# Which comes first on VectorE at a stage border: the first tile's low parts or the second tile's weighted product

### What does this kernel compute?

```python
def rms_norm(x, w):
    xf = x.astype(jnp.float32)
    y = xf * lax.rsqrt(jnp.mean(xf * xf, axis=-1, keepdims=True) + NORM_EPS)
    return (y * w.astype(jnp.float32)).astype(x.dtype)
...
    for l in range(DEPTH):                      # DEPTH = 2
        h = swiglu(rms_norm(x, norm_pre[l, 0]), ffn1_gate[l], ffn1_up[l], ffn1_down[l])
        x = x + 0.5 * rms_norm(h, norm_post[l, 0])
        h = parallel_head_groups(rms_norm(x, norm_pre[l, 1]), cos, sin, w_in[l], ...)
        x = x + rms_norm(h, norm_post[l, 1])
        h = memory_cross_attention(rms_norm(x, norm_pre[l, 2]), rms_norm(mem, mem_norm[l]), ...)
        x = x + rms_norm(h, norm_post[l, 2])
        h = swiglu(rms_norm(x, norm_pre[l, 3]), ffn2_gate[l], ffn2_up[l], ffn2_down[l])
        x = x + 0.5 * rms_norm(h, norm_post[l, 3])
...
    # second block: one more mixer (mixer2) and a squared-ReLU MLP, each in the same frame
```

### What was edited?

In VectorE's program for a border, the call that makes the first tile's low parts (or, where plain columns follow, copies half of them) stands ahead of the product of the second tile's first half with its norm's weights. Before, it stood behind. The instructions, their number and their operands are the same.

```diff
@@ def residual_vector(e, r, gain, following, clear=()):
             gain_vector(e, r, 0, 0, gain)
             sum_vector(e, r, 0, gain, following)
-            gain_vector(e, r, 1, 0, gain)
             if following is not None:
                 keep_vector(e, r, 0, following)
+            gain_vector(e, r, 1, 0, gain)
             sum_vector(e, r, 1, gain, following)
```

### Where does the old version spend its time?

How to read it: one execution, slowest core, us unless ns; L and a number is a source line. 1 busy time by engine, 2 the same in 40 slices (tenths; PEclk the granted TensorE clock), 3 DMA queues, 4 the chain that set the end, 5 groups by cost and what they waited for, 6 DMA issues and landing times.

```text
span 1878.5 us, 27219 instructions
## 1 busy us (share of the span) xinstructions
PE 1820.8 (97%) x11562; PEld 1592.1 (85%) x11562; DVE 1123.8 (60%) x1576; ACT 902.7 (48%) x1330; POOL 241.0 (13%) x207
## 2 busy tenths in 40 slices
PE   6999999999999999999999999999999999999998
PEld 5888899998788888888899999688888888758887
DVE  4677585443577666765775554557665342547665
ACT  5557564351455454545575352355454235125443
POOL 0000017331000000000014542000000022210000
PEclk9999999999999999999999999999999999789999
DMA  9564543323536654765353423426655531126551
GB/s 333 202 202 137 157 160 88 91 69 122 202 106 222 198 181 157 245 196 186 114 176 94 116 65 124 156 97 232 199 181 168 168 111 47 35 67 223 193 187 61
DMA packets 210818, 284.90 MB, mean 152 GB/s; under 512 B 7896, under 2 KB 186249, under 8 KB 210569
## 3 DMA queue, kind: packets, MB, share of 16 engines
q1 hardware_dynamic: 210697, 283.15, 46.9%
HBM read 282.09 MB, written 1.05 MB: 151 GB/s over the span
## 4 chain that ended last, share of the span: by engine, by line
PE 87%; DVE 6%; ACT 3%; issue 1%; POOL 1%; DMA 1%; SPq 0%; DVEq 0%; POOLq 0%; ACTq 0%
PE psum L978 18%; PE psum L491 12%; PE psum L493 12%; PE psum L492 12%; PE psum L980 8%; PE psum L1399 3%; PE psum L1453 3%; PE psum L1383 3%; PE psum L1488 3%; DVE weights_lo L435 2%; PE psum L1388 1%; PE psum L977 1%; ACT weights_hi L428 1%; PE psum L1467 1%; PE psum L1229 1%
## 5 line engine op out<-in xcount | busy, mean ns | idle before, releaser
L978 PE MATMUL psum<-x_hi_lo,weights_hi 128*128 128x512 f32 x1504 | 526.4, 398 | 1.4 <-DVE arena L1121 1.4
L435 DVE TENSOR_TENSOR weights_lo<-weight_ring,weights_hi 128x2048 fp32r<-128x2048 f32 x192 | 434.1, 2290 | 143.8 <-ACT weights_hi L428 143.7
L428 ACT CAST weights_hi<-weight_ring 128x2048 fp32r<-128x2048 f32 x192 | 359.6, 1906 | 28.7 <-DVE xnT L2887 11.8
L980 PE MATMUL psum<-x_hi_lo,weights_lo 128*128 128x256 f32 x1316 | 369.2, 281 | 0.0
L978 PEld LDWEIGHTS psum<-x_hi_lo,weights_hi 128*128 128x128 f32 x1504 | 273.9, 188 | 55.2 <-DVE arena L1121 2.4
L980 PEld LDWEIGHTS psum<-x_hi_lo,weights_lo 128*128 128x128 f32 x1316 | 248.6, 189 | 7.4
L984 ACT COPY arena<-psum 128x256 f32<-128x256 f32 x188 | 69.4, 373 | 274.7 <-PE psum L978 274.1
L491 PE MATMUL psum<-weights_hi,h_hi_lo 128*128 128x512 f32 x480 | 187.9, 391 | 1.6 <-DVE h_hi_lo L3047 1.1
L493 PE MATMUL psum<-weights_hi,h_hi_lo 128*128 128x512 f32 x480 | 186.9, 389 | 0.0
L492 PE MATMUL psum<-weights_lo,h_hi_lo 128*128 128x512 f32 x480 | 186.8, 389 | 0.0
L492 PE MATMUL psum<-weights_lo,x_hi_lo 128*128 128x256 f32 (+1 forms) x544 | 161.6, 297 | 0.0
(11 more groups left out here) (485 smaller groups left out, 3436.9 us busy)
## 6 DMA issues: line engine op xcount, KB each, us to landing
weight_ring<-in_ffn_gate SPq DMA_DIRECT2D x44, 1024.0 KB, 5.5
weight_ring<-in_ffn_up SPq DMA_DIRECT2D x44, 1024.0 KB, 5.4
weight_ring<-in_ffn_down SPq DMA_DIRECT2D x44, 1024.0 KB, 5.0
weight_ring<-in_w_in SPq DMA_DIRECT2D x44, 1024.0 KB, 5.7
weight_ring<-in_mlp_w SPq DMA_DIRECT2D x32, 1024.0 KB, 5.4
weight_ring<-in_w_out SPq DMA_DIRECT2D x12, 1024.0 KB, 5.0
weight_ring<-in_xattn_k SPq DMA_DIRECT2D x8, 1024.0 KB, 5.3
weight_ring<-in_xattn_v SPq DMA_DIRECT2D x8, 1024.0 KB, 5.4
```

Source lines behind the costliest of these rows:

```text
L428: e.op.copy(hi_of(key), ring_t[:, slot_of(key), :]).then_inc(hi_cut.step(key), 1)
L435: e.op.tensor_tensor(w_lo[:, slot_of(key), :], ring_t[:, slot_of(key), :], hi_of(key).bitcast(F32), SUB).then_inc(lo_cut.step(key), 1)
L978: m = T.matmul(psum[:, b, :], part(0, k), flat(x_hl[:, k]), start=k == 0, stop=k == KD - 1)
L980: T.matmul(psum[:, b, 256:512], part(1, k), x_hl[:, k, 0, :], start=False, stop=False)
```

### How long did it take before?

| | |
|---|---|
| median of 3 runs | 1880.09 us (1874.53 to 1880.2) |
| profiled execution | 1880.26 us, span 1878.5 us |
| TensorE busy | 1820.8 us, 97% |
| VectorE busy | 1123.8 us, 60% |
| ScalarE busy | 902.7 us, 48% |
| chain that ended last | PE 87%, DVE 6%, ACT 3% |
| low parts of the columns, L673 | 36 instructions, 23.2 us |
| weighted product, L631 | 40 instructions, 27.4 us; idle before it 45.5 us, for L588 |

### Did it help?

Run time stayed within half a per cent, down by 0.25%.

| | before | after |
|---|---|---|
| median, 15 runs each | 1879.02 us (1873.83 to 1880.2) | 1873.63 us (1867.21 to 1876.36) |
| profiled execution, span | 1880.26 us, 1878.5 us | 1873.15 us, 1871.4 us |
| TensorE busy | 1820.8 us | 1820.6 us |
| chain that ended last | PE 87%, DVE 6%, ACT 3% | PE 87%, DVE 6%, ACT 3% |

The ratio is 0.9975, 95% interval 0.9965 to 0.9985: 0.25% faster, 4.7 us with 2.8 to 6.6 by that interval (the two medians are 5.4 us apart). The predicted 1873.1 us is 0.5 us off the median.

A forecast was written before the change was run, and what follows sets the result against it. TensorE, busy 97% of the span, was taken as the bound; 5.4, 1.8 and 0.5 us made 7.7, less about 0.7 lost: 1880.1 - 7 = 1873.1 us, 8 times in 10 between 1868.5 and 1878.

The forecast's parts named there:

- That the order alone held TensorE: Border after the first ffn1: VectorE stands behind the second tile's square and product; the swap removes nearly all of TensorE's 1.33 us wait.
- That it is the low parts, not the second tile freed of them: At borders the next stage's first product needs the first tile's low parts; about 8.1 us of waiting over eight borders.
- the six borders: Borders that leave the factor out: low parts fit in VectorE's idle time before the product, 5.4 us back in all.
- That the second tile sets the gain after ffn1: Two borders after ffn1: the second tile's mean comes about 0.9 us earlier and sets the gain, 1.8 us for both.
- The border after the second ffn2: The border that copies plain columns: perhaps 0.5 us gained.
- The 0.7 us that were to be lost later: Where the next stage waits for weights or for VectorE: about 0.7 us of the 7.7 us sum lost.
- The slower side: Nine borders: the later product delays the second tile's chain by up to 0.3 us, 2.7 us, to 1882.8 us.

### Why was the prediction right, and where its terms were off?

**The main cause.** TensorE begins each stage with the first tile's columns and waited for their low parts, which VectorE made only after a product that stood in the queue for a square of ScalarE. With the low parts ahead of that product, TensorE's waits for them fell from 9 (11.5 us) to the one at the start (3.4 us), and TensorE is 6.9 us earlier over the nine borders between stages.

**What the times say of it.** The ratio, 0.9975 (4.7 us, 2.8 to 6.6 by its interval), gives less than 6.9 us. Executions of one program differ by how long TensorE ran at the lower granted clock: of two of the kernel before, the one of 1880.26 us has a stretch of 13.70 us at 0.50 in the second block's mixer that the one of 1873.91 us has not, and it costs 6.4 us. Two with nearly the same mean granted clock, the changed kernel's fastest, 1867.21 us at 0.993, and the kernel before's 1873.91 us at 0.994, are 6.7 us apart. The changed kernel's 15 runs lie at 0.988 to 0.993; 19 runs of the kernel before lie at 0.988 to 0.994, 9 of them at 0.994. Whether the change brings more of the lower clock, no run shows.

**What was luck.** The gain was put at 7 us, above the interval of the measured one (2.8 to 6.6 us), and the likeliest outcome was put at over 0.3% faster (0.64), where 0.25% was measured. The half microsecond between the predicted and the measured time says little: the prediction started from 1880.1 us, the median of three runs, where 15 runs gave 1879.02 and 19 others 1874.75 us. And 7 us is so near the 6.9 us of the trace because two errors cancel, as told below.

**That the order alone held TensorE.** The prediction read, at the border after the first ffn1 (the feed-forward sublayer that opens a layer), that the low parts' input was ready before the product (210.48 us) began, and that the low parts came after it. The Trainium skill, "TensorE: Matmul & The Clock Gate", section "Architectural detail: the array is 16× 32×32, not 1× 128×128", says that VectorE works strictly in the order in which its instructions were queued; the trace agrees, as the low parts started at 211.09 us, behind the product, though their first high part was done at about 209.4 us (208.79 us and 0.59 us for one), 1.7 us earlier. Right: TensorE's start went from 211.91 to 210.96 us, and its wait from 1.33 to 0.06 us.

**That it is the low parts, not the second tile freed of them.** The change does both. At the six borders where a tile is turned (transposed by TensorE) ahead of the multiplication with its root, TensorE waits for no turn of the second tile, before or after the change; what they give is there at the first product already (0.90 us after the first mixer, 0.87 us behind the turn). Putting the low parts later still, behind the second tile's mean and both its products, took 1897.55 us, ratio 1.0105, with 21.6 us of waiting for the low parts, the 3.4 us of the start among them. There, counted from the product ahead of them, the second tile's mean came 0.58 us earlier than in the kernel before and its sum with the residual 0.48 us later (border after the first mixer). Putting only the first half's low part ahead took all waits away at eight borders, and gave 6.0 of the 6.9 us.

**That the second tile sets the gain after ffn1.** Predicted 0.9 us and not 1.33 at these two borders, as TensorE waits again for the second tile's turn. Measured 0.93 and 0.94: the product starts 1.27 us earlier, and behind the turn 0.34 us of it is gone, most of it by a longer wait there (1.11 in place of 0.80 us at the first). With the second half's low part left in the second tile's way, they gave 0.59 and 0.60.

**Terms that were off.** The six borders were put at 0.9 us each, 5.4 us, from the one border that was read (0.96 us of waiting). They gave 0.87, 0.74, 0.75, 0.87, 0.70 and 0.90, 4.8 us, since some waits were 0.82 us and 0.06 us stays. The border after the second ffn2, where VectorE copies plain columns in place of low parts, was put at 0.5 us and gave 0.25: its first product came 0.79 us earlier, but the second tile's mean waits there for ScalarE's square, 0.66 us in the changed kernel, and its turn gave the rest back. VectorE's timeline there, in the changed kernel:

```profile
1458.76 0.22 DVE L637 SCALAR_TENSOR_TENSOR inv_rms<-ssq,out_floor 128x1 f32<-128x1 f32 x1 [0.66 <-ACT unread_squares L588]
```

The 0.7 us that were to be lost later, where a stage waits for weights or VectorE, is the step that failed. The two first traces seem to show it (0.84 and 0.85 us of new waiting for the low parts of weights in the two mixers, 0.54 us less twice just ahead), but a second profile of the kernel before has the same. Against that profile nothing that the change moved was lost there; the sum came out by luck, because the overestimates at the borders (0.6 and 0.25 us) are about as large as the loss that was not there.

**The slower side.** It was to come from the second tile being delayed by up to 0.3 us at nine borders. After the first ffn1 the opposite held: its mean started at 211.66 and not 212.28 us, although the high parts ahead of it came 0.31 us later in that profile (209.10 in place of 208.79 us).

### What carries over to other kernels?

On an engine that works in order, look at each instruction that waits and ask what stands behind it with its input ready and a busier engine waiting for its result; a swap there needs no new work. Take the gain per place from the second wait as well as the first: here 1.33 us of waiting gave 0.9, and 0.84 gave 0.25, because the next thing that the busy engine needs did not come earlier by as much. And profile the kernel before twice before a difference in a far stage is put down to a change.

### What did the runs show of the hardware that was not expected?

With the low parts later still, TensorE's waits of about 2.3 us at the borders were followed in four of nine places by 3.40 us at a granted clock of 0.50, the lower level of 1.2 GHz. Starts of successive matmuls in such a stretch are 0.21 us apart in place of 0.12 us; the stretch cost 1.4 us a time, about as much as the 1.4 us by which the wait had grown. Behind the waits of 0.8 to 1.3 us at the same borders in the kernel before, neither of its profiles has such a stretch.

```profile
747.92 0.41 PE L491 MATMUL psum<-weights_hi,x_hi_lo 128*128 128x256 f32 x1
748.13 0.41 PE L492 MATMUL psum<-weights_lo,x_hi_lo 128*128 128x256 f32 x1
748.34 0.41 PE L493 MATMUL psum<-weights_hi,x_hi_lo 128*128 128x256 f32 x1
```

That is TensorE's timeline in this kernel, behind a wait of 2.32 us.

The same subtraction of weights on VectorE (128 x 2048, two inputs in SBUF) took 2.29 us in one execution of the kernel before and 3.46 us in another, both times beside GpSimd's products (L1351). The Trainium skill, "SBUF — State Buffer", section "Who interferes with whom", says that a VectorE instruction with two inputs in SBUF contends with a GpSimd instruction that reads SBUF, and that the order of issue decides who waits; the two durations agree with it. So do GpSimd's: its product that starts within 0.02 us of the subtraction took 3.43 us in the execution where the subtraction took 2.29 us, and 1.30 us where it took 3.46 us. No run here separated the two engines, so the contention is argued and not shown. Why the lower clock comes in more executions of one kernel than of another also stays open.
